# Planned order with a rank offset and a number of free banks for each kind of operation

**Profiler page.** How to read it: one execution, slowest core, us unless ns; L and a number is a source line. 1 busy time by engine, 2 the same in 40 slices (tenths; PEclk the granted TensorE clock), 3 DMA queues, 4 the chain that set the end, 5 groups by cost and what they waited for, 6 DMA issues and landing times.

```text
span 953.7 us, 20533 instructions; the slowest of 8 cores (946.2 to 953.7 us)
## 1 busy us (share of the span) xinstructions
PE 909.7 (95%) x7164; PEld 521.4 (55%) x7264; DVE 635.0 (67%) x924; ACT 500.2 (52%) x875; POOL 182.7 (19%) x240
## 2 busy tenths in 40 slices
PE   2889999999999999999999999999999999999998
PEld 1446656675656765656756694454444444444443
DVE  4658986568866578666698787987788632323343
ACT  4658866657676657666677748743333322222100
POOL 6531400000000000000001000114445434333200
PEclk9899999999999999999999999999999999999999
DMA  8797512121311212211107012011212294432297
GB/s 249 204 236 218 140 34 46 24 57 23 68 34 35 57 23 46 56 26 32 24 13 121 15 29 51 1 40 29 44 24 39 44 236 103 109 91 67 85 301 256
DMA packets 34324, 79.34 MB, mean 83 GB/s; under 512 B 3888, under 2 KB 5040, under 8 KB 34224
## 3 DMA queue, kind: packets, MB, share of 16 engines
q0 software_dynamic: 15216, 26.61, 17.8%
q1 hardware_dynamic: 16560, 43.00, 13.4%
q10 hardware_dynamic: 2448, 8.40, 3.0%
HBM read 87.83 MB, written 16.78 MB: 110 GB/s over the span
## 4 chain that ended last, share of the span: by engine, by line
PE 87%; DMA 4%; issue 3%; ACT 3%; DVE 2%; POOL 1%; SPq 0%; DVEq 0%; ACTq 0%; POOLq 0%
PE pb L908 20%; PE pb L1015 14%; PE pb L926 14%; PE pb L1001 11%; PE pb L962 7%; PE pb L1023 6%; PE pb L953 5%; PE pb L938 3%; PE pb L982 3%; PE pb L914 2%; DMA xt<-xh 2%; DMA xt<-xo 1%; DMA wr<-w_in 1%; PE pb L899 1%; PE pb L992 1%
## 5 line engine op out<-in xcount | busy, mean ns | idle before, releaser
L908 PE MATMUL pb<-hTo,wr 128*128 128x512 bf16 x727 | 176.8, 385 | 7.2 <-DMA wr<-w_in 2.1
L1051 ACT ACTIVATE sq<-pb 128x512 bf16<-128x512 f32 (+1 forms) x120 | 70.1, 585 | 113.7 <-PE pb L908 113.5
L1068 ACT ACTIVATE E<-pb 128x512 bf16<-128x512 f32 x192 | 102.8, 591 | 22.6 <-PE pb L938 22.6
L820 POOL DMA_DIRECT2D wr<-w_in x68 | 37.6, 554 | 402.2 <-PE pb L908 233.4
L908 PEld LDWEIGHTS pb<-hTo,wr 128*128 128x128 bf16 x768 | 70.9, 99 | 79.2 <-issue 7.8
L1001 PE MATMUL pb<-hTo,wr 128*128 128x512 bf16 x501 | 110.1, 379 | 0.6
L926 PE MATMUL pb<-wr,hTo 128*128 128x128 bf16 x1536 | 107.4, 221 | 0.8 <-ACT E L1068 0.8
L926 PEld LDWEIGHTS pb<-wr,hTo 128*128 128x128 bf16 x1536 | 97.9, 120 | 5.8 <-issue 1.3
L1161 DVE SCALAR_TENSOR_TENSOR kT<-pb,cf,lr 128x512 bf16<-128x512 f32 (+1 forms) x72 | 71.0, 986 | 39.9 <-ACT lr L1060 39.3
L1198 DVE TENSOR_TENSOR acc<-pb,acc 128x512 f32<-128x512 f32 x64 | 71.3, 1114 | 24.2 <-PE pb L953 24.0
L1058 ACT ACTIVATE lr<-pb,cf 128x512 f32<-128x512 f32 (+1 forms) x120 | 81.3, 678 | 9.0 <-PE pb L914 4.5
(11 more groups left out here) (88 smaller groups left out, 1360.1 us busy)
## 6 DMA issues: line engine op xcount, KB each, us to landing
wr<-w_in POOLq DMA_DIRECT2D x68, 256.0 KB, 4.7
xt<-xo SPq DMA_DIRECT2D x16, 512.0 KB, 8.7
xt<-xh SPq DMA_DIRECT2D x16, 512.0 KB, 5.3
gl<-gates SPq DMA_DIRECT2D x32, 256.0 KB, 2.8
xf<-xo ACTq DMA_DIRECT2D x16, 512.0 KB, 5.7
out<-ot SPq DMA_DIRECT2D x16, 512.0 KB, 5.3
gates<-gs SPq DMA_DIRECT2D x24, 256.0 KB, 2.1
gates<-early SPq DMA_DIRECT2D x8, 256.0 KB, 11.9
```

The source lines that it names most:

```text
L908: ins = tn.matmul(ps[:, 0:one.n], w[:, kc, :], src[:, kc, one.t0:one.t0 + one.n], start=(kc == 0), stop=(kc == 7))
L1068: sc.activation(self.E[i % NE][:, h].rearrange("p b c q -> p (b c q)"), self.bank[one.src.banks[h][1]][:], AF.Exp, scale=8.0).then_inc(S[" ...
```

**Old kernel.**

| what | value |
|---|---|
| time, median of 3 runs (lowest to highest) | 956.1 us (955.1 to 956.75) |
| profiled execution | 954.71 us, span of its slowest core 953.7 us |
| spans of the 8 cores | 946.2 to 953.7 us |
| PE busy | 909.7 us, 95% of the span |
| DVE, ACT, POOL busy | 635.0, 500.2, 182.7 us |

**Task.**

```python
# x (4, 4096, 1024) f32, w_in (1024, 10240); windows/dilations (128,1), (512,4), (2048,16); 8 heads of 64
h = _rmsnorm(x, norm_g[l])
proj = jnp.einsum('bsd,dn->bsn', h, w_in[l])
a_u, a_v, a_gate, b_qkv, b_gate, g_a, g_b = jnp.split(proj, split_pts, axis=-1)
# branch A: gelu(u) * (tril(W_s) @ layernorm(gelu(v)) + b_s) in chunks of 128 tokens
ya = _gmlp_sgu(a_u, a_v, a_ws[l], a_bs[l], a_ln_g[l], a_ln_b[l]) * jax.nn.silu(a_gate)
ya = jnp.einsum('bsc,cd->bsd', ya, w_oa[l])
# branch B: for each pattern p: rmsnorm of q and k, then query t attends keys t, t-d, ..., t-window;
# the three outputs are weighted by their softmax denominators
yb = _dilated_mixture(qkv, b_qn_g[l], b_kn_g[l]).reshape(bsz, seq, B_WIDTH)
yb = jnp.einsum('bsc,cd->bsd', yb * jax.nn.silu(b_gate), w_ob[l])
merged = jax.nn.sigmoid(g_a) * ya + jax.nn.sigmoid(g_b) * yb
x = x + jnp.einsum('bsd,de->bse', merged, w_out[l])
```

**Change tried.** Every operation's rank gets a constant of its kind (`LATE`), some kinds get another number of banks that must stay free (`SPARE`), and `PATIENCE` goes from 0.1 to 0. The gate tiles are handed out at a rate of 32 in 240 tasks for 32 in 262, with a credit of three at the first attention step, and the lag of `pv` and `ac` behind their scores goes from 5 to 6. The operations, their tiles, shapes and buffers stay as they are; the order on each engine and the banks differ.

```diff
     def op(self, kind, engine, size, late=0.0, ready=(), **more):
         ops = self.kinds.setdefault(kind, [])
-        one = Op(kind, engine, len(ops), size, self.pos + late, tuple(ready), **more)
+        if kind in SPARE:
+            more["spare"] = SPARE[kind]
+        one = Op(kind, engine, len(ops), size, self.pos + late + LATE.get(kind, 0), tuple(ready), **more)
...
-PATIENCE = 0.1
+PATIENCE = 0
+
+
+LATE = {"a1": 2.1, "ac": 3, "bg": -0.6, "ev0": 3, "ex": -0.2, "ez": 0.2, "fw": -3.2, "gp": -0.4, "hT": 0.6,
+        "mk": 3, "pv": -1.3, "qn": -1.5, "rs": 1.5, "sc": -0.2, "sp": 3.2, "sq": -0.4, "ss": -6, "v": 3,
+        "vg": -6, "yb": -0.2}
+SPARE = {"a1": 1, "bg": 1, "fo": 1, "gp": 2, "qk": 0, "tp": 2, "ug": 0, "v": 0}
...
-    rate = N_GATES / 262
+    rate = N_GATES / 240
...
+    o.credit = 3
     for n in range(N_STEPS):
         o.weights_of(n + 2)
         after = []
         if n + 1 < N_STEPS:
-            nq, after = o.step(n + 1, 2, 5)
+            nq, after = o.step(n + 1, 2, 6)
```

**After the run.** The edit saved 0.73% of the run time.

The changed kernel takes 948.55 us, the kernel before 955.59 us (medians of five runs each), a ratio of 0.9927 (95% interval 0.9913 to 0.9941): 0.7% or 7 us faster. The forecast was 951 us. One of the five runs of the changed kernel took 1041.99 us, with four of its cores at a granted clock of 0.88 to 0.91; the ratios and the times of the experiments leave such slow runs out.

A forecast was written before the change was run, and what follows sets the result against it. TensorE was taken to bound all but the first 72 us, where the input's way in sets the pace. Gains of 2 + 3 + 1 = 6 us, cut to 5 us for new waits, gave 951 us, range 944 to 958 us.

The forecast's parts named there:

- The turn to the gMLP branch: Between attention and gMLP branch, with waits for the normalised v of 1.6 us: about 1 us of 2.3 us idle saved.
- hidden stalls: Projection matmuls among attention tiles take 0.243 us against 0.220 us, 17 us over 727; an earlier-ready order may win 1 us.
- better ranks: From 72 us on, where TensorE idles 1.6 us per 100 us, they may save half of that idle time.
- Three gate tiles of credit: At the start, gate tiles handed out at the first step stand in TensorE's holes, 1.8 us each; given 2 us.
- DMA engines for full from 24 to 48 us: At the start the input's way in sets the pace; TensorE idles 3.7 us there, mostly loads no order shortens.
- Some 11 us from 72 to 650 us: TensorE's idle time by the stretches after the start, from which the forecast took its savings of idle.
- The other side: Without a spare bank, q, k and v tiles delay ss or scores: 12 steps, 0.5 us each, 962 us; slower by over 0.2%: 0.20.
- 3 us of idle: From 72 to 650 us: idle saved by better ranks and in the turn to the gMLP branch, 3 us in all.
- new waits: Some waits the changed order would bring in; for them the 6 us sum was cut to a forecast of 5 us.
- nothing was to be had behind 650 us: After 650 us the stage is full, so no gain was expected there.

**Why the forecast time was near and its reasons only in part.**

The main cause of the measured 7 us is the numbers of free PSUM banks in the plan: two sets of them shorten two stages, one only together with the new pacing (here: PATIENCE 0, the faster gate rate with its credit, and the lag of 6). The free banks alone brought the time to 0.9975 of before, PATIENCE with the pacing alone to 1.0006, both together to 0.9928. It is not the rank offsets. With the offsets alone the kernel took 1.0001 times the kernel before; with all but the offsets those 0.9928, against 0.9927 for the whole change. Lost time means here the time from matmul start to matmul start less the columns at 2.4 GHz, mean over cores with complete records.

- **The turn to the gMLP branch, 2.9 us less lost.** Forecast: 1 us of 2.3 us of idle. Lost time fell from 6.2 to 3.3 us, and did so with the new free banks alone, at 0.9975 (0.9963 to 0.9987) of the time before. With new numbers for the q, k and v tiles only (and the new pacing) it stayed at 5.6 us, so the other six carry it. Of these `bg` has the number that it had before, and `fo` acts behind the turn; which of the other four (`a1`, `gp`, `tp`, `ug`) it is was not tried. Set for the operations behind the attention only, together with the offsets, the new numbers gave 5.9 us and no gain in time. Whether the attention's order has a part in it, or the offsets undo it there, no run tells. The mechanism was forecast, the term was mis-sized: busy time showed 2.3 us of idle where 6.2 us were lost.
- **The attention, 4.5 us less lost.** Forecast: some 2 us of idle and 1 us of hidden stalls, won by better ranks. It fell from 21.5 to 17.0 us. Neither the free banks alone (22.0), nor PATIENCE with the pacing alone (21.5), nor the offsets alone (24.3) win anything; banks and pacing together give 19.1 us, and with new numbers for the q, k and v tiles alone they still give 19.2. The offsets add the last 2.1 us on top of the rest, where alone they cost 2.8. The forecast's "better ranks" is the wrong step: it named the part of the change that brings nothing by itself.
- **Why the offsets come to nothing in the time.** With them put into the otherwise finished change the attention won 2.1 us and the turn lost 0.9 us (2.4 to 3.3). The 1.2 us left are less than the two measured ratios can tell apart (0.9911 to 0.9945 without, 0.9913 to 0.9941 with them). The start's mean was 2.4 us longer in the profiled execution (34.7 to 37.1), but TensorE's first 48 operations stand in the same order in both kernels, so this is not shown to come from the offsets.
- **What the 4.5 us are.** On core 0, from 96 us on, before the change ten gaps above 0.12 us in TensorE's stream summed to 3.6 us; afterwards one of 0.3 us was left. The view of waits names five of them on the slowest core with complete records, and four were for a bank: a v tile's for one that the exponential still held (1.0 us in two), a gate tile's for one of k (0.4 us) and one of the accumulation (0.2 us); in the fifth a sum of squares waited 0.6 us for its data. The rest, about 1 us, is changes between score matmuls and others: 174 before, 164 after, at 0.097 us each.
- **The start, forecast 2 us won, in fact nothing won.** Three gate tiles of credit were to fill the waits for the input. This step failed: up to 72 us both kernels run the same eight gate tiles (64 matmuls), and the three tiles of the credit came between 76.9 and 84.3 us, behind the holes. The waits for normalised chunks stayed (20.2 and 20.7 us). The forecast also took the DMA engines for full from 24 to 48 us, where the row shows a share of 0.78. On the slowest complete core the start lost 1.5 us more than before (37.5 to 39.0).
- **What else happened at the start.** With PATIENCE 0 one of the eight early gate tiles went in front of a q tile and waited 2.3 us for its weights, which were still on their way at a DMA share of 1.0. All eight cores then ran for a while at half the clock, where before three did. With only the start's seven places of TensorE's order put back, the mean lost time of the start fell from 37.1 to 33.9 us; the time, 0.9919 (0.9902 to 0.9936) of before, could not be told from 0.9927. Over all kernels the order's effect is smaller. Six kernels share the new order of TensorE's first 48 operations: 6 to 8 of their cores were below the full clock from 24 to 48 us, and their mean starts were 31.7 to 37.1 us, 34.6 us on average. Five have the old order of the first 45: 1 to 5 cores, and 32.7 to 33.9 us, 33.1 us on average. So the swap goes with the half clock on more cores and some 1.5 us of start, but executions with one and the same order differ by up to 5.4 us, and no gain in time by undoing it is shown.
- **The idle time that the forecast counted.** Some 11 us from 72 to 650 us were read from a core whose trace lacked 100 of 7264 matmul records. A core with all of them was idle for 4.9 us from 96 to 650 us. That the won time still exceeded these 4.9 us comes from stalls inside the busy time. The Trainium skill, in "Perfetto Trace Analysis", section "Identifying the Most-Contended Engine", warns that matmul busy time is a poor measure of the distance to the roofline as matmuls are pipelined. The trace agrees: 7.4 us of lost time went in attention and turn, of which the busy rows had shown 4.9 us at most.
- **The other side.** The strongest way to a slower kernel was that q, k and v tiles without a spare bank crowd out the score and sum-of-squares tiles. The same two numbers, with the new pacing, gave 2.3 us less in the attention and 0.9971 (0.9958 to 0.9983) of the time. Alone among the numbers of free banks they were not tried.
- **The size.** The forecast sum was 2 us at the start, 3 us of idle, 1 us of stalls and 1 us off for new waits. It came near 7 us by luck: nothing was won at the start, and 7.4 us behind it, where 4 us were forecast. The 3 us did not follow from its own reading either, as half of 1.6 us per 100 us is some 4 us up to 600 us, with 1 us of the turn on top. That nothing was to be had behind 650 us held (2.2 us lost in both kernels).

Open stays which of the other free banks shortens the turn, what PATIENCE 0 does with the free banks alone, and what the early gate tile's place costs in time.

**What to carry to other kernels.**

A kernel whose order is fixed by a planner can be tuned by what the planner believes of a scarce resource, here how many PSUM banks must be free before a tile may be placed, and the parts of such a tuning are not additive: three groups of settings that each gave 0.9975, 1.0001 and 1.0006 gave 0.9927 together. Test groups of them alone and left out, and keep those that the left-out run needs; the twenty rank offsets here could go at no measured cost. Compare by time between matmul starts, stage by stage, on cores whose records are complete, and look at the start by itself, as the slowest core's luck with its loads hides microseconds won or lost there. Before a difference there is put down to a change, compare the orders: here two kernels with the same order of their first 48 operations had starts of 31.7 and 34.7 us.

**What the hardware showed beyond that.**

**A change between score matmuls and others costs TensorE 0.097 us.** The score matmuls use half the rows (64x128), all others 128. Whatever stands before or behind them, the interval is on average 0.097 us above the columns' time (the medians by pair of kinds lie between 0.095 and 0.113 us); within one kind it is 0.003 us. In the kernel before, core 5 (timeline):

```profile
380.79 0.61 PE L953 MATMUL pb<-E,Vaug 128*128 128x128 bf16 x8
...
381.33 0.62 PE L938 MATMUL pb<-qT,kT 64*128 64x128 bf16 x16
```

Eight matmuls of 128 columns take 0.45 us from 380.79, and the scores begin at 381.33, 0.09 us later. From 96 us on there are 174 such changes in the kernel before, of which 170 without another stall cost 16.5 us, and 164 that cost 15.9 us after. The Trainium skill, in "TensorEngine Tiling (Array Packing)", section "Key Properties", says that changing the tiling mode drains TensorE. The 0.097 us a change would fit that; the trace shows the longer interval and not its reason. Fewer, longer groups of scores may win some of these 16 us; no run here tried it.

**The start with holes ran at half the clock.** In the changed kernel, core 3, in steps of 3 us (us, PE, PEclk, DMA, GB/s):

```profile
30.00:33.00 3.00, 1.21 (x16) 1.00 0.99 212
33.00:36.00 3.00, 0.95 (x3) 0.70 1.02 293
36.00:39.00 3.00, 3.00 (x9) 0.50 1.07 257
39.00:42.00 3.00, 3.00 (x19) 0.66 0.91 285
42.00:45.00 3.00, 2.95 (x21) 1.00 0.10 31
```

TensorE was busy for 1.21 of 3 us and then 0.95 of 3 us, and the granted clock fell to 1.2 GHz just as work came; the gate tile's eight matmuls and the q tile behind it took 3.57 and 3.18 us for 1.9 us at full clock. The Trainium skill, in "TensorE: Matmul & The Clock Gate", section "What's actually happening", says that the clock is halved when the array has been idle and restored when it has been busy; the rows agree. Not every hole did it: core 3 of the kernel before was busy for 1.13 of the 3 us from 27 to 30 us and kept the full clock.
